# Two per-head chains with PSUM banks of their own in the inverse of a gated delta rule, inside a two-block kernel on eight cores

**Profile.** The page is one execution under the profiler, slowest core; times in us unless marked ns, Lnnn a source line. Parts: engine busy times, 40 slices in busy tenths (PEclk is TensorE's granted clock), DMA queues, the critical chain, the costliest instruction groups (busy, mean ns, idle before and its releaser), DMA issues.

```text
span 2122.7 us, 35556 instructions; the slowest of 8 cores (2111.8 to 2122.7 us)
## 1 busy us (share of the span) xinstructions
PE 1833.7 (86%) x15804; PEld 1777.4 (84%) x15804; DVE 1330.9 (63%) x1339; ACT 915.1 (43%) x1085; POOL 124.7 (6%) x113
## 2 busy tenths in 40 slices
PE   6999999999999999999999999979999878883001
PEld 5789999999999999999999999968898878782000
DVE  3667878855444455555557675676566575846977
ACT  4543433444343455555544344545655573631000
POOL 3000000000000000000000000000000000014820
PEclk9999999999999999999999999999999988886555
DMA  9975666665555445445445666534444365788997
GB/s 307 309 240 188 225 233 221 217 214 182 179 180 184 172 161 168 168 159 168 170 159 191 209 218 235 183 120 132 131 157 158 120 217 181 255 294 295 340 337 250
DMA packets 60457, 436.64 MB, mean 206 GB/s; under 512 B 6896, under 2 KB 7536, under 8 KB 7664
## 3 DMA queue, kind: packets, MB, share of 16 engines
q1 hardware_dynamic: 50208, 364.53, 50.6%
q0 software_dynamic: 9216, 67.11, 9.3%
q10 hardware_dynamic: 880, 2.71, 0.4%
HBM read 434.07 MB, written 0.26 MB: 205 GB/s over the span
## 4 chain that ended last, share of the span: by engine, by line
PE 76%; DVE 8%; DMA 7%; ACT 4%; POOL 3%; issue 2%; SPq 0%; DVEq 0%; POOLq 0%; ACTq 0%
PE bank L486 20%; PE bank L488 20%; PE bank L487 20%; DMA arena<-in_peer_v,arena 5%; PE bank L483 3%; DVE w_lo L1279 3%; POOL arena L1901 2%; PE bank L493 2%; ACT w_hi L857 2%; PE bank L492 2%; DMA arena<-in_w_ada 1%; DMA arena<-in_w_in 1%; PE bank L745 1%; DMA arena<-in_w_query 1%; PE bank L522 1%
## 5 line engine op out<-in xcount | busy, mean ns | idle before, releaser
L1279 DVE TENSOR_TENSOR w_lo<-arena,w_hi 128x2048 fp32r<-128x2048 f32 x304 | 694.2, 2290 | 472.1 <-ACT w_hi L857 468.8
L486 PE MATMUL bank<-h_hi,w_hi 128*128 128x256 f32 x3008 | 865.8, 288 | 20.9 <-DVE w_lo L1279 10.2
L487 PE MATMUL bank<-h_lo,w_hi 128*128 128x256 f32 x3008 | 854.5, 284 | 0.0
L488 PE MATMUL bank<-h_hi,w_lo 128*128 128x256 f32 x3008 | 854.4, 284 | 0.0
L486 PEld LDWEIGHTS bank<-h_hi,w_hi 128*128 128x128 f32 x3008 | 580.7, 193 | 27.6 <-issue 17.8
L857 ACT ACTIVATE w_hi<-arena 128x2048 fp32r<-128x2048 f32 x304 | 579.5, 1906 | 31.5 <-DMA arena<-in_w_ada 18.8
L487 PEld LDWEIGHTS bank<-h_lo,w_hi 128*128 128x128 f32 x3008 | 580.9, 193 | 0.3
L488 PEld LDWEIGHTS bank<-h_hi,w_lo 128*128 128x128 f32 x3008 | 580.3, 193 | 0.0
L866 ACT ACTIVATE arena<-bank,par 128x256 f32<-128x256 f32 x144 | 68.5, 475 | 396.1 <-PE bank L488 395.8
L833 PE MATMUL bank<-arena,same_token 128*32 128x512 f32 x8 | 6.1, 927 | 174.7 <-DVE arena L1812 174.7
L833 PEld LDWEIGHTS bank<-arena,same_token 128*32 128x32 f32 x8 | 1.2, 157 | 179.2 <-issue 177.8
(11 more groups left out here) (366 smaller groups left out, 2245.0 us busy)
## 6 DMA issues: line engine op xcount, KB each, us to landing
arena<-in_w_in SPq DMA_DIRECT2D x216, 1024.0 KB, 5.1
arena<-in_w_ada SPq DMA_DIRECT2D x48, 1024.0 KB, 8.1
arena<-in_w_out SPq DMA_DIRECT2D x32, 1024.0 KB, 6.3
arena<-in_w_pb SPq DMA_DIRECT2D x16, 1024.0 KB, 5.0
arena<-in_w_pa SPq DMA_DIRECT2D x16, 1024.0 KB, 5.9
arena<-in_w_query SPq DMA_DIRECT2D x16, 1024.0 KB, 16.4
arena<-in_x ACTq DMA_DIRECT2D x1, 2048.0 KB, 17.2
arena<-in_x SPq DMA_DIRECT2D x1, 2048.0 KB, 13.7
```

Source lines behind the costliest of these rows:

```text
L486: mm(bank[:, 0:T], wh, hi[:, k, :], start=first, stop=False)
L487: mm(bank[:, 0:T], wh, lo[:, k, :], start=False, stop=False)
L488: ins = mm(bank[:, 0:T], wl, hi[:, k, :], start=False, stop=last)
L1279: v.tensor_tensor(w_lo[s][:, :, :], raw[s], w_hi[m % HI][:, :, :].bitcast(F32), ALU.subtract).then_inc(split, 1)
```

**Old kernel.**

| what | us |
|---|---|
| three timed runs | 2124.47, 2286.91, 2292.72 |
| span of the profiled execution, slowest core | 2122.7 |
| spans of the eight cores there | 2111.8 to 2122.7 |
| TensorE matmul busy in that span | 1833.7 (86%) |
| VectorE busy | 1330.9 (63%) |
| ScalarE busy | 915.1 (43%) |

**Reference program.**

```python
def _gated_delta(q, k, v, beta, g):
    """Gated delta rule: S_t = exp(g_t) S_{t-1} (I - beta_t k_t k_t^T) + beta_t k_t v_t^T, o_t = S_t^T q_t.
    q, k: (B,S,H,DK) l2-normalised; v: (B,S,H,DV); beta, g: (B,S,H). Chunkwise WY form."""
    q = _chunk(q.astype(jnp.float32) * (B_DK ** -0.5))
    k = _chunk(k.astype(jnp.float32))
    v = _chunk(v.astype(jnp.float32))
    beta = _chunk(beta.astype(jnp.float32))
    gc = jnp.cumsum(_chunk(g.astype(jnp.float32)), axis=-1)
    incl = jnp.tril(jnp.ones((CHUNK, CHUNK), dtype=bool))
    strict = jnp.tril(jnp.ones((CHUNK, CHUNK), dtype=bool), k=-1)
    L = jnp.exp(jnp.where(incl, gc[..., :, None] - gc[..., None, :], -jnp.inf))
    kb = k * beta[..., None]
    M = jnp.eye(CHUNK, dtype=jnp.float32) + jnp.where(
        strict, jnp.einsum('...td,...sd->...ts', kb, k) * L, 0.0)
    u = lax.linalg.triangular_solve(M, v * beta[..., None], left_side=True,
                                    lower=True, unit_diagonal=True)
    w = lax.linalg.triangular_solve(M, kb * jnp.exp(gc)[..., None], left_side=True,
                                    lower=True, unit_diagonal=True)
    a_qk = jnp.einsum('...td,...sd->...ts', q, k) * L
    qg = q * jnp.exp(gc)[..., None]
    g_last = gc[..., -1:]
    kd = k * jnp.exp(g_last - gc)[..., None]
    dl = jnp.exp(g_last)[..., None]

    def step(S, inp):
        qg_c, kd_c, u_c, w_c, a_c, dl_c = inp
        v_new = u_c - jnp.einsum('bhtd,bhdv->bhtv', w_c, S)
        o = (jnp.einsum('bhtd,bhdv->bhtv', qg_c, S)
             + jnp.einsum('bhts,bhsv->bhtv', a_c, v_new))
        S = S * dl_c + jnp.einsum('bhsd,bhsv->bhdv', kd_c, v_new)
        return S, o

    S0 = jnp.zeros((qg.shape[1], qg.shape[2], B_DK, B_DV), jnp.float32)
    _, o = lax.scan(step, S0, (qg, kd, u, w, a_qk, dl))
    return _unchunk(o)
```

```python
    # in second_block, b_q, b_k, b_v, b_b, b_a being slices of xn @ w_in
    qkv = _causal_conv_silu(jnp.concatenate([b_q, b_k, b_v], axis=-1), gdn_conv_w[l])
    ...
    o_b = _gated_delta(gq, gk, gv, beta, g)
    o_b = _gated_rmsnorm(o_b, b_z.reshape(b, s, B_V_HEADS, B_DV), gdn_norm_g[l])
    mix = jnp.concatenate([o_a.reshape(b, s, A_WIDTH), o_b.reshape(b, s, B_WIDTH)], axis=-1)
    h = h + mix @ w_out[l]
```

**Patch.** The seven levels run as two chains, one per head. Every step on TensorE, ScalarE and VectorE that took both heads in one go is now two steps with a semaphore count each. `cd` of head n is in bank 4 + 2n, and both of its updates (transposes, then inverses) are side by side in bank 5 + 2n. `dD` is reordered so that a head's transposes and inverses are neighbours, and one subtraction over 512 columns updates both of one head, where before one updated the transposes of both heads and another the inverses of both. The semaphore `lv_inv` goes. The copy to `dcd` is two copies of 256 columns. The first subtractions and the last one are split by head, and the making of `dA` stands ahead of the first `cross`.

```diff
--- before.py
+++ after.py
@@ -373,8 +373,8 @@
         v_turned, bv_ready, kk_ready, bc_ready, dex_ready, dex_done, dmask_done = (
             sem("v_turned"), sem("bv_ready"), sem("kk_ready"), sem("bc_ready"), sem("dex_ready"), sem("dex_done"),
             sem("dmask_done"))
-        lv_mask, lv_inv, lv_cd, lv_cd_copied, lv_dd, lv_new = (
-            sem("lv_mask"), sem("lv_inv"), sem("lv_cd"), sem("lv_cd_copied"), sem("lv_dd"), sem("lv_new"))
+        lv_mask, lv_cd, lv_cd_copied, lv_dd, lv_new = (
+            sem("lv_mask"), sem("lv_cd"), sem("lv_cd_copied"), sem("lv_dd"), sem("lv_new"))
         u1_mm, u1_copied, r2_mm, r2_ready, u2_mm, u2_copied, do_ready, do_copied = (
             sem("u1_mm"), sem("u1_copied"), sem("r2_mm"), sem("r2_ready"), sem("u2_mm"), sem("u2_copied"),
             sem("do_ready"), sem("do_copied"))
@@ -734,32 +734,33 @@
                 ins.then_inc(bc_ready, 1)
                 gap(g, 1)
 
-                pe.wait_ge(lv_mask, g * 7 + 1)
-                for q in range(4):
-                    ins = turn(banks[5][:, q * P:(q + 1) * P], dC[:, q, :])
-                ins.then_inc(lv_dd, 1)
+                for n in range(2):
+                    pe.wait_ge(lv_mask, g * 14 + n + 1)
+                    for c in range(TT):
+                        ins = turn(banks[5 + 2 * n][:, c * P:(c + 1) * P], dC[:, 2 * n + c, :])
+                    ins.then_inc(lv_dd, 1)
                 gap(g, 2)
                 for l in range(1, 7):
-                    pe.wait_ge(lv_mask, g * 7 + l + 1)
-                    for q in range(4):
-                        ins = mm(banks[4][:, q * P:(q + 1) * P], dC[:, q, :], dD[:, q, :], start=True, stop=True)
-                    ins.then_inc(lv_cd, 1)
+                    for n in range(2):
+                        pe.wait_ge(lv_mask, g * 14 + 2 * l + n + 1)
+                        for c in range(TT):
+                            ins = mm(banks[4 + 2 * n][:, c * P:(c + 1) * P], dC[:, 2 * n + c, :], dD[:, 4 * n + c, :],
+                                     start=True, stop=True)
+                        ins.then_inc(lv_cd, 1)
                     gap(g, 1 + 2 * l)
-                    pe.wait_ge(lv_cd_copied, g * 6 + l)
-                    if l > 1:
-
-                        pe.wait_ge(lv_inv, g * 5 + l - 1)
-                    if l < 6:
-                        for q in range(4):
-                            mm(banks[5][:, q * P:(q + 1) * P], dD[:, 4 + q, :], dcd[:, q, :], start=True, stop=True)
-                    for q in range(4):
-                        ins = mm(banks[6][:, q * P:(q + 1) * P], dcd[:, q, :], dD[:, 4 + q, :], start=True, stop=True)
-                    ins.then_inc(lv_dd, 1)
+                    for n in range(2):
+                        pe.wait_ge(lv_cd_copied, g * 12 + 2 * l + n - 1)
+                        for c in range(TT):
+                            cd, inv = dcd[:, 2 * n + c, :], dD[:, 4 * n + TT + c, :]
+                            if l < 6:
+                                mm(banks[5 + 2 * n][:, c * P:(c + 1) * P], inv, cd, start=True, stop=True)
+                            ins = mm(banks[5 + 2 * n][:, T + c * P:T + (c + 1) * P], cd, inv, start=True, stop=True)
+                        ins.then_inc(lv_dd, 1)
                     gap(g, 2 + 2 * l)
 
-                pe.wait_ge(lv_new, g + 1)
                 for n in range(2):
-                    ins = mm(banks[4][:, n * P:(n + 1) * P], dD[:, 4 + 2 * n, :], dbv[:, 2 * n, :], start=True, stop=True)
+                    pe.wait_ge(lv_new, 2 * g + n + 1)
+                    ins = mm(banks[4][:, n * P:(n + 1) * P], dD[:, 4 * n + 2, :], dbv[:, 2 * n, :], start=True, stop=True)
                 ins.then_inc(u1_mm, 1)
                 gap(g, 15)
                 pe.wait_ge(u1_copied, g + 1)
@@ -771,7 +772,7 @@
                 gap(g, 16)
                 pe.wait_ge(r2_ready, g + 1)
                 for n in range(2):
-                    ins = mm(banks[6][:, n * P:(n + 1) * P], dD[:, 5 + 2 * n, :], dr2[:, n, :], start=True, stop=True)
+                    ins = mm(banks[6][:, n * P:(n + 1) * P], dD[:, 4 * n + 3, :], dr2[:, n, :], start=True, stop=True)
                 ins.then_inc(u2_mm, 1)
                 if g + 1 < GROUPS:
                     turn_values(g + 1)
@@ -1182,8 +1183,10 @@
                 gap(g, 1)
                 gap(g, 2)
                 for l in range(1, 7):
-                    act.wait_ge(lv_cd, g * 6 + l)
-                    fn(dcd, banks[4].rearrange("p (q t) -> p q t", t=P), ACT.Copy).then_inc(lv_cd_copied, 1)
+                    for n in range(2):
+                        act.wait_ge(lv_cd, g * 12 + 2 * l + n - 1)
+                        fn(dcd[:, 2 * n:2 * n + 2, :], banks[4 + 2 * n][:, 0:T].rearrange("p (c t) -> p c t", t=P),
+                           ACT.Copy).then_inc(lv_cd_copied, 1)
                     gap(g, 1 + 2 * l)
                     gap(g, 2 + 2 * l)
                 act.wait_ge(u1_mm, g + 1)
@@ -1679,38 +1682,47 @@
                     ins = v.tensor_tensor(w, w, banks[4 + n][:, T + P:2 * T], ALU.mult)
                 link(ins)
 
-                def cross(l):
-                    for n in range(2):
-                        ins = v.tensor_tensor(dC[:, 2 * n:2 * n + 2, :], dM[:, 3 * n:3 * n + 3:2, :],
-                                              b3(masks[:, l, :], 2), ALU.mult)
-                    return ins
-
-                cross(0).then_inc(lv_mask, 1)
                 for n in range(2):
                     v.tensor_tensor(dA[:, n, :, :], banks[7][:, 0:2 * OWN].rearrange("p (a t) -> p a t", t=OWN),
                                     dW[:, 3 * n + 1:3 * n + 3, P - OWN:P], ALU.mult)
-                dve.wait_ge(lv_mask, g * 7 + 1)
-                v.tensor_tensor(dD[:, 4:8, :], b3(ident[:, :], 4), dC, ALU.subtract)
+
+                def cross(l, n):
+                    return v.tensor_tensor(dC[:, 2 * n:2 * n + 2, :], dM[:, 3 * n:3 * n + 3:2, :],
+                                           b3(masks[:, l, :], 2), ALU.mult)
+
+                def minus(dst, src, n, at):
+                    return v.tensor_tensor(dst, src, banks[5 + 2 * n][:, at * P:(at + dst.shape[1]) * P].rearrange(
+                        "p (q t) -> p q t", t=P), ALU.subtract)
+
+                for n in range(2):
+                    cross(0, n).then_inc(lv_mask, 1)
+                dve.wait_ge(lv_mask, g * 14 + 2)
+                for n in range(2):
+                    ins = v.tensor_tensor(dD[:, 4 * n + 2:4 * n + 4, :], b3(ident[:, :], 2), dC[:, 2 * n:2 * n + 2, :],
+                                          ALU.subtract)
+                link(ins)
                 gap(g, 1)
-                dve.wait_ge(lv_dd, g * 7 + 1)
-                link(v.tensor_tensor(dD[:, 0:4, :], b3(ident[:, :], 4), banks[5].rearrange("p (q t) -> p q t", t=P), ALU.subtract))
-                cross(1).then_inc(lv_mask, 1)
+                for n in range(2):
+                    dve.wait_ge(lv_dd, g * 14 + n + 1)
+                    cross(1, n)
+                    minus(dD[:, 4 * n:4 * n + 2, :], b3(ident[:, :], 2), n, 0).then_inc(lv_mask, 1)
                 gap(g, 2)
                 gap(g, 3)
                 for l in range(2, 7):
 
-                    dve.wait_ge(lv_cd, g * 6 + l - 1)
-                    cross(l)
-                    dve.wait_ge(lv_dd, g * 7 + l)
-                    v.tensor_tensor(dD[:, 0:4, :], dD[:, 0:4, :], banks[5].rearrange("p (q t) -> p q t", t=P),
-                                    ALU.subtract).then_inc(lv_mask, 1)
-                    v.tensor_tensor(dD[:, 4:8, :], dD[:, 4:8, :], banks[6].rearrange("p (q t) -> p q t", t=P),
-                                    ALU.subtract).then_inc(lv_inv, 1)
+                    for n in range(2):
+                        dve.wait_ge(lv_cd, g * 12 + 2 * l + n - 3)
+                        cross(l, n)
+                    for n in range(2):
+                        dve.wait_ge(lv_dd, g * 14 + 2 * l + n - 1)
+                        inv = dD[:, 4 * n:4 * n + 4, :]
+                        minus(inv, inv, n, 0).then_inc(lv_mask, 1)
                     gap(g, 2 * l)
                     gap(g, 1 + 2 * l)
-                dve.wait_ge(lv_dd, g * 7 + 7)
-                v.tensor_tensor(dD[:, 4:8, :], dD[:, 4:8, :], banks[6].rearrange("p (q t) -> p q t", t=P),
-                                ALU.subtract).then_inc(lv_new, 1)
+                for n in range(2):
+                    dve.wait_ge(lv_dd, g * 14 + 13 + n)
+                    inv = dD[:, 4 * n + 2:4 * n + 4, :]
+                    minus(inv, inv, n, 2).then_inc(lv_new, 1)
                 gap(g, 14)
                 gap(g, 15)
                 dve.wait_ge(r2_mm, g + 1)
```

**Forecast.** TensorE was taken to bound groups 0 to 2, with less to fill waits in group 3. Gains of 1 + 1 + 1 less 1 us gave 2 us off 2124.5: 2122.5 us, range 2114 to 2131.

**Effect.** About level: a run takes 0.16% less time than it did.

The changed kernel takes 2121.26 us (median), the kernel before 2124.64 us; the ratio is 0.9984 with a 95% interval of 0.9977 to 0.9992, so 0.16% or 3.4 us faster (1.7 to 4.9 us by the interval). The medians are over all 20 executions of each kernel, and the ratio leaves out those in which one die ran long at a lower clock (3 of the changed kernel, 5 of the kernel before). The profiled execution's slowest core has a span of 2118.7 us, against 2122.7 us.

A forecast was written before the change was run, and what follows sets the result against it.

The forecast's parts named there:

- The step on the last group: Group 3: of the chain's own waits for the updates and the copy, 2.3 us, 1 us is won back.
- The step on the first three groups: Groups 0 to 2: only idle time the chain causes returns, about 1 us in group 2 and 1 in groups 0 and 1.
- The cost of making dA first: Every group: making dA ahead of the first cross costs 0.3 us a group, about 1 us in all.
- The feared cost: Head 1's later update and twice the handovers hold TensorE about 0.3 us in each of 24 levels: about 2132 us.

**Why the prediction was right, and where its terms missed.**

It forecast 2122.5 us, a gain of 2 us that can't be measured; 2121.26 us was measured, a gain of 3.4 us (1.7 to 4.9) that can. The range and the verdict hold. That the sum came near is in part luck: the last group gave more than twice its term, the first three gave nothing of theirs on the median core, and the cost was mostly absent.

**The main cause.** The gain that the runs pin down, 2.3 of the 3.4 us, is made in the last group of the delta rule, where some steps have no weight pieces to cover a handover. With both heads in one chain TensorE stood idle there for 0.8 us until VectorE's update, 0.7 us until ScalarE's copy and 0.8 us until the last update; with a chain per head these came to 0.2 us, for each engine works on one head while the next engine works on the other. The last group's stretch, from its first key product to its first product with the inverse, fell from 94.3 to 92.0 us. Of that 1.6 us is the same on all eight cores (0.6 us behind level 4, 1.0 us behind level 6); the rest varies from core to core. With only that group split the kernel was 2.3 us faster (ratio 0.9989, 0.9979 to 0.9999) and the stretch was 92.1 us; with the first three split it stayed at 94.2 us. The whole time of that last kernel decides nothing: its ratio, 0.9983 (0.9959 to 1.0008), allows no gain as well as all of it.

**It is the overlap, not the banks or the merged update.** With banks, copies and updates as in the change but every wait for both heads, the three waits were back, at 1.4, 0.8 and 0.8 us, and the kernel was slower than before (ratio 1.0025, 1.0013 to 1.0037). And with the small products moved out of four more gaps the joint chain waited 5.2 us in total, the split one 0.4 us; the stretches were 98.2 and 94.0 us. The overlap uses the banks: VectorE reads head 0's updates in bank 5 while TensorE writes head 1's in bank 7, where the kernel before had both heads in each bank. No run splits the chain within the old banks. The Trainium skill, "PSUM — Partial Sum Buffer", section "PSUM bank collisions raise a hardware error", says that two engines must not access one bank on the same partitions at a time. No run here shows a collision; all overlap here is between different banks.

**The step on the last group: right mechanism, wrong size.** The prediction listed its waits, 0.8, 0.8 and 0.7 us, and took 1 us of the 2.3. In fact 2.1 us of waits went. Not all of it is time: of level 5's 1.4 us only 0.6 passed on, because the next thing on the path is VectorE's score work, which starts when the updates end (1.36 us after level 4's products before, 0.76 us after); TensorE's wait for it grew from 1.8 to 2.5 us. The last update's 1.0 us passed whole. Some 0.2 us came at earlier levels, and 0.4 us stands in the stretch between scores and level 6, where the granted clock falls to its half. That is how 2.3 us come about, about as much as the listed waits, but not by their simple sum.

**The step on the first three groups: too large, and in one of them hidden by the clock.** The prediction gave 2 us back there, 1 us in the third group and 1 us in the first two together. Over the three the median core took 264.0 us before and 263.9 us after. The first group was 0.4 us shorter and the second 0.3 us longer. In the third TensorE's wait for VectorE's update went from 3.5 to 2.9 us, and the group took 78.4 us both times, but not at the same clock: it spent 6.8 us at 1.2 GHz, half the clock, instead of 3.4. Where the joint chain met the longer spell too, on three cores of the kernel with only the first group split, the third group took 79.3 us. So at the same clock the split gained 0.7 to 0.9 us there, near the 1 us forecast, and the longer spell took it back. All 24 profiled cores with the split chain in that group had the longer spell; why is open.

**The cost of making dA first: it shows in one group of four.** The change has VectorE make dA, the masked products of queries and keys, ahead of the first masks of the levels. The prediction put this at 0.3 us a group, 1 us in all. In the second group the first product of the levels came 0.3 us later on all eight cores (20.8 instead of 20.5 us after the first key product), as VectorE's steps ahead of it took 1.86 us instead of 1.54. In the others it came no later (the last group: 43.6 us before and after). The change also cuts VectorE's first subtraction in two there, and no run tells the two apart.

**The feared cost** of later second updates and twice the handovers, 0.3 us per level, did not come: in the last group the wait for an update was 0.2 us in all, as head 0's products run while head 1 is updated. With the waits for both heads the first three groups took 268.5 us instead of 264.0, a part of it at half the clock.

**What stays open.** About 1 us of the 3.4, less than the intervals resolve; that the 2.3 us pass whole to the slowest core is likewise known only to 0.2 to 4.5 us, from the kernel with the last group alone split. One candidate: in the first group the granted clock falls to 1.2 GHz for two spells of 3.4 us on some cores and not on others, which is a difference of 3 us, and cores escaped it on 16 of 32 occasions with the split chain there and on 2 of 24 with the joint one. With that group alone split the time was the same within its interval (ratio 1.0001, 0.9981 to 1.0021).

**What to carry to other kernels.**

Splitting a chain in two so that each engine works on one half while the next works on the other pays per handover that nothing else covers, here 0.7 to 1.0 us each; count those steps in the trace's waits. In the groups that had other work in every gap, six levels each, the change was worth 0.9 us at best, at the same clock, and cost 0.3 us at worst. Then look at what comes last behind the step: here VectorE's next work took back more than half of what TensorE won at level 5. If banks are given per half, the waits must be per half too: the same layout with joint waits was 0.25% slower than no split at all.

**What was not expected of the hardware.**

Half the columns are not half the time: the copy of 128x512 from PSUM took 598 ns on ScalarE, one of 128x256 384 ns, so the split costs 170 ns of ScalarE a level. VectorE's subtractions of a PSUM bank show the same; duration in ns min/median/max, core 7 after:

```profile
L1694 DVE TENSOR_TENSOR arena<-arena,bank x36: 421/682/690, 1564.4 to 1800.2; 128x512 f32<-128x512 f32 x30, 128x256 f32<-128x256 f32 x6
```

Two of 256 columns take 0.84 us where one of 512 takes 0.68. The Trainium skill, "VectorE: DVE Perf Modes", section "The TRN2 errata — SBUF-src ops pay a fixed extra latency per instruction", says of operations that read SBUF that many small ones each pay a latency that one large one pays once. The trace agrees for these subtractions, which read `dD` from SBUF beside the bank: the two small ones take 0.16 us longer. The change keeps most of this cost away, since VectorE still has two updates of 512 columns per level, now one per head, and only the first and the last are of 256.

The granted clock moved single stretches by as much as the change itself: the second products of level 6 in the last group took 1.9 us at half the clock and 1.1 us on the four cores that had it whole (with the waits for both heads), the first group 95 or 92 us, and the third lost its gain to 3.4 us more at half the clock. So a step is compared by its waits, and a stretch on all eight cores and only among those with as much time at half the clock.
